# Latent products from one 384-column matmul, keys of two heads loaded in parts, and the last output rows in column halves

## The edit

The latent weights' high and low parts now lie side by side. Per slice of 128 inputs, one matmul of the high tokens against both (384 columns) and one of the low tokens against the high weights (192 columns) take the place of three of 192. ScalarE copies the first 192 columns, and VectorE adds the other 192 to them, at the place of `lat` in the script. The keys of stick-breaking heads 2 and 3 are loaded up to column 1720 (`TAIL_FROM`) with the store of value tile 14; head 2's remaining 344 columns go to a place of their own with tile 12, and head 3's to `h_hi` after the last value stores. Some small tiles share one place and some query semaphores are merged. In the output projection the last group's last four products are made for one half of the columns and then for the other, and the add, the squares, the scaling and the store of that group go by halves.

```diff
--- before.py
+++ after.py
-        lat_hi = sb("lat_hi", [P, KT, LAT_COLS], F32R)
-        lat_lo = sb("lat_lo", [P, KT, LAT_COLS], F32R)
+        lat_both = sb("lat_both", [P, KT, 2, LAT_COLS], F32R)
+        lat_hi, lat_lo = lat_both[:, :, 0], lat_both[:, :, 1]
...
         def latent_bank(j):
             n = key_tile(lat_tiles[j])[1]
-            return ps[0:n, 5 if second_bank(j) else 6, 0:P + DH]
+            return ps[0:n, 5 if second_bank(j) else 6, 0:2 * (P + DH)].rearrange("p (t c) -> p t c", t=2)
...
                 for d in range(KT):
-                    still = h_hi[:, d, c0:c0 + n], h_lo[:, d, c0:c0 + n]
-                    for i, (w, h) in enumerate(three_pass(lat_hi[:, d, 0:P + DH], lat_lo[:, d, 0:P + DH], *still)):
-                        ins = nc.tensor.matmul(latent_bank(j), h, w, start=d == 0 and i == 0, stop=d == KT - 1 and i == 2)
+                    nc.tensor.matmul(latent_bank(j), h_hi[:, d, c0:c0 + n], lat_both[:, d, :, 0:P + DH], start=d == 0,
+                                     stop=d == KT - 1, skip_group_check=True)
+                    ins = nc.tensor.matmul(latent_bank(j)[:, 0], h_lo[:, d, c0:c0 + n], lat_hi[:, d, 0:P + DH], start=False,
+                                           stop=d == KT - 1, skip_group_check=True)
                 ins.then_inc(lat_done, 1)
...
-                nc.scalar.activation(latr[0:n, j % 4, :], latent_bank(j), ACT.Copy).then_inc(raw_done, 1)
+                nc.scalar.activation(latr[0:n, j % 4, :], latent_bank(j)[:, 0], ACT.Copy).then_inc(half_done, 1)
...
+            def add_low_latent(j):
+                dve.wait_ge(half_done, j + 1)
+                at = latr[0:key_tile(lat_tiles[j])[1], j % 4, :]
+                nc.vector.tensor_tensor(at, latent_bank(j)[:, 1], at, ALU.add).then_inc(raw_done, 1)
...
+                elif what == "lat":
+                    add_low_latent(i)
...
+SPLIT_HEADS = (2, 3)
+TAIL_HEAD = 2
+TAIL_FROM = halves(*score_units(1)[-1])[1][1]
...
             load_stick_keys(sp, scr, 1, ki, early_in["kc_in"][1])
+            for part in range(2):
+                sp.dma_start(early_in["tail"][DH * part:DH * part + DH, :].bitcast(F32),
+                             scr["k_c"][part, TAIL_HEAD, :, TAIL_FROM:]).then_inc(early_in["kc_in"][TAIL_HEAD], 16)
         elif k == 13:
             sp.wait_ge(sel_st, 16 * GROUPS)
             for m in range(1, HEADS // 2):
                 load_query_pair(sp, scr["q_c"][1], early_in["queries"][1][m], m, early_in["q_in"][1][m])
         elif k == 14:
+            for h in SPLIT_HEADS:
+                load_stick_keys(sp, scr, h, h_hi[:, h, :], early_in["kc_in"][h], 0, TAIL_FROM)
             for m in (1, 2):
                 load_query_pair(sp, scr["q_c"][0], early_in["queries"][0][m], m, early_in["q_in"][0][m])
...
-def load_stick_keys(sp, scr, h, place, signal):
+def load_stick_keys(sp, scr, h, place, signal, a=0, b=NKEY):
 
     for part in range(2):
-        sp.dma_start(place[DH * part:DH * part + DH, :].bitcast(F32), scr["k_c"][part, h]).then_inc(signal, 16)
+        sp.dma_start(place[DH * part:DH * part + DH, a:b].bitcast(F32), scr["k_c"][part, h, :, a:b]).then_inc(signal, 16)
...
+    def head_keys(h, a, b):
+
+        if h == TAIL_HEAD and a >= TAIL_FROM:
+            return early_in["tail"][:, a - TAIL_FROM:b - TAIL_FROM]
+        return kc[h][:, a:b]
...
             seam.late_store(sp, n)
+        load_stick_keys(sp, scr, 3, kc[3], kc_in[3], TAIL_FROM)
         load_query_pair(sp, scr["q_c"][0], queries[0][3], 3, q_in[0][3])
-        load_stick_keys(sp, scr, 2, kc[2], kc_in[2])
         seam.wait_values_stored(sp)
...
-        for h in range(3, HEADS):
+        for h in range(4, HEADS):
...
-            pe.wait_ge(kc_in[h], 32)
-            pe.wait_ge(q_in[g][h // 2], 32)
+            pe.wait_ge(kc_in[h], 64 if h in SPLIT_HEADS else 32)
+            pe.wait_ge(q_in[g][h // 2], early_in["q_count"][g][h // 2])
             for half, a, b in halves(c0, c1):
                 for part in range(2):
-                    ins = nc.tensor.matmul(slot(u)[:, half, :], queries[g][h // 2][:, part, h % 2, :], kc[h][:, a:b], start=part == 0, stop=part == 1)
+                    ins = nc.tensor.matmul(slot(u)[:, half, :], queries[g][h // 2][:, part, h % 2, :], head_keys(h, a, b), start=part == 0, stop=part == 1)
...
-    products = [(k, 1) for k in EARLY_OUT] + [(k, g) for k in both for g in range(GROUPS)] + [(k, g) for g in range(GROUPS) for k in LAST]
+    ALL, LAST_G = tuple(range(HALVES)), GROUPS - 1
+    products = [(k, 1, ALL) for k in EARLY_OUT] + [(k, g, ALL) for k in both for g in range(GROUPS)] + [(k, g, ALL) for g in range(LAST_G) for k in LAST]
+    products += [(k, LAST_G, (c, )) for c in ALL for k in LAST]
+    pieces = [(g, ALL) for g in range(LAST_G)] + [(LAST_G, (c, )) for c in ALL]
...
+            for i, (g, cs) in enumerate(pieces):
+                at = columns(cs)
+                sp.wait_ge(scaled, i + 1)
+                sp.dma_start(out[P * g:P * g + P, at], res[:, g, at]).then_inc(out_st, 16)
+            sp.wait_ge(out_st, 16 * len(pieces))
...
+            for i, (g, cs) in enumerate(pieces):
+                at, whole = columns(cs), cs == ALL
+                act.wait_ge(added, i + 1)
+                nc.scalar.activation(junk[:, at], res[:, g, at], ACT.Square,
+                                     accum_out=ms[:, g:g + 1] if whole else part_ms[:, cs[0]:cs[0] + 1]).then_inc(sq_done, 1)
+                if not whole and cs[-1] < ALL[-1]:
+                    continue
...
+            for i, (g, cs) in enumerate(pieces):
+                at = columns(cs)
+                dve.wait_ge(mixed, i + 1)
+                nc.vector.tensor_tensor(res[:, g, at], ps[:, HALVES * g:HALVES * g + HALVES, :].rearrange("p a b -> p (a b)")[:, at],
+                                        xt[:, g, at], ALU.add).then_inc(added, 1)
+                if cs != ALL and cs[-1] < ALL[-1]:
+                    continue
+                dve.wait_ge(sq_done, i + 1)
                 m, y, a, b = ms[:, g:g + 1], inv[:, g:g + 1], tmp[:, g, 0:1], tmp[:, g, 1:2]
+                if cs != ALL:
+                    chain(nc.vector.tensor_tensor(m, part_ms[:, 0:1], part_ms[:, 1:2], ALU.add))
...
-                nc.vector.scalar_tensor_tensor(out=res[:, g, :], in0=res[:, g, :], scalar=y, in1=g_row[:],
-                                               op0=ALU.mult, op1=ALU.mult).then_inc(scaled, 1)
+                for some in [cs] if cs == ALL else [(c, ) for c in ALL]:
+                    now = columns(some)
+                    nc.vector.scalar_tensor_tensor(out=res[:, g, now], in0=res[:, g, now], scalar=y, in1=g_row[:, now],
+                                                   op0=ALU.mult, op1=ALU.mult).then_inc(scaled, 1)
```

More of the change, by code:

```diff
@@ L11 @@
+import math
 from collections import namedtuple
@@ L271, in project_tokens @@
         stored = [sem(f"stored{i}") for i in range(STAGES)]
-        lat_done, raw_done = sem("lat_done"), sem("raw_done")
+        lat_done, half_done, raw_done = sem("lat_done"), sem("half_done"), sem("raw_done")
         lsq_done, lms_done, lroot_done, lat_scaled = sem("lsq_done"), sem("lms_done"), sem("lroot_done"), sem("lat_scaled")
@@ L751 @@
                   "wait_products_taken wait_products_made wait_differences wait_values_stored")
+SMALL = 256
 PREVIOUS = 4
@@ L832, in keys_and_choice, with small @@
     w_hi, w_lo, stage, mask = (places[n] for n in ("w_hi", "w_lo", "stage", "mask"))
[L833 to L839, removed]
+    small_at = [0]
+    def small(*shape):
+        a, n = small_at[0], math.prod(shape)
+        small_at[0] += n
+        assert a + n <= SMALL
+        flat = places["small"][:, a:a + n]
+        return flat.rearrange("p (g n) -> p g n", g=shape[0]) if len(shape) == 2 else flat
+    pow2, ones, cand = small(ROUNDS), small(1), small(ROUNDS)
+    ext, wid = small(GROUPS, 8), small(GROUPS, ROUNDS)
+    mids, up = small(GROUPS, ROUNDS + 1), small(GROUPS, ROUNDS)
     keys_place = plain["ki"][:].bitcast(F16)
@@ L2190, in project_out @@
         ms = sb("ms", [P, GROUPS])
+        part_ms = sb("part_ms", [P, HALVES])
         root = sb("root", [P, GROUPS])
@@ L2200, in project_out, with columns @@
         block = ctx.enter_context(nc.Block())
+        def columns(cs):
+            return slice(BANK * cs[0], BANK * cs[-1] + BANK)
         @block.sync
@@ L2208, in _ @@
                     sp.dma_start(g_row[:], t["final_norm_g"].partition_broadcast(P)).then_inc(g_in, 16)
[L2209 to L2212, removed]
+            for i, (g, cs) in enumerate(pieces):
[3 more added lines that the diff above has]
+            sp.wait_ge(out_st, 16 * len(pieces))
         @block.tensor
         def _(pe):
-            for k, g in products:
+            for k, g, cs in products:
                 if k in LATE_OUT:
@@ L2220, in _ @@
                     pe.wait_ge(y_lo_done, 1)
```

(18 more changed lines are left out.)

## The computation

```python
h = rmsnorm(x, g_norm)                              # 16 meta tokens + 2048 frames, 1024 wide
proj = einsum('btd,de->bte', h, w_in)
(q_a, ckv, q_i, k_i, w_i, g_a, q_b, k_b, v_b, g_b, q_c, k_c, v_c, g_c) = split(proj)
ckv = rmsnorm(ckv, kv_norm_g)                       # 128 latent columns, k_i has 64
y_a = dsa_mixer(...)                                # top-256 keys by k_i scores, attention in ckv
y_b = swa_sink_mixer(...)
# stick breaking, 8 heads of 64:
z = einsum('bqhd,bshd->bhqs', q_c, k_c) * D_HEAD ** -0.5
sp = where(causal, softplus(z), 0.0)
a = exp(where(causal, z - cumsum(sp, reverse=True), -inf))
y_c = einsum('bhqs,bshd->bqhd', a, v_c)
out = rmsnorm(x + einsum('bte,ed->btd', concat(y_a, y_b, y_c gated by silu), w_out), final_norm_g)
```

## Where the time went without the edit

| what | before |
|---|---|
| time, median of 3 runs | 710.01 us |
| the profiled execution: its own time | 711.09 us |
| its span, slowest core (core 1) / all cores | 709.2 us / 696.2 to 709.2 us |
| TensorE busy over the span | 630.5 us (89%) |
| VectorE / ScalarE busy | 421.7 us (59%) / 342.7 us (48%) |
| TensorE busy, 140 to 150 us / 170 to 180 us | 10.00 of 10 us / 8.08 of 10 us |
| latent matmuls in 170 to 180 us (192 columns) | 49 in 5.51 us |
| 400-column matmuls of line 469, first start to last start | 59.98 to 62.56 us, 14 steps |
| ScalarE's takings of a batch's second latent (line 576) | at 165.29 and at 175.38 us |
| TensorE's waits around the first scores | 3.01 us for scaled latents (line 498), 4.68 us for `ki` (line 1072) |
| TensorE granted clock, 205 to 220 us / 452 to 460 us | 0.50 / 0.71 |

### One profiled run, no edit

How to read it: one execution, slowest core, us unless ns; L and a number is a source line. 1 busy time by engine, 2 the same in 40 slices (tenths; PEclk the granted TensorE clock), 3 DMA queues, 4 the chain that set the end, 5 groups by cost and what they waited for, 6 DMA issues and landing times. The chain is left out here.

```text
span 709.2 us, 11558 instructions; the slowest of 8 cores (696.2 to 709.2 us)
## 1 busy us (share of the span) xinstructions
PE 630.5 (89%) x4427; PEld 562.9 (79%) x4427; DVE 421.7 (59%) x706; ACT 342.7 (48%) x656; POOL 115.1 (16%) x96
## 2 busy tenths in 40 slices
PE   2878999988859999999999999699978989999895
PEld 1867999987748889998688888577766879898784
DVE  4563665657625734899999927286755345443344
ACT  4443564556645643144453124356655846557141
POOL 0241131200010220102105424020041411000000
PEclk9989899999977999999999999899999999999988
DMA  8869786425131362222225875999700200000071
GB/s 207 261 201 266 230 248 187 139 97 164 46 113 30 105 154 95 71 96 102 96 63 160 216 182 143 225 244 281 165 5 30 90 31 3 1 2 1 8 290 60
DMA packets 82052, 90.49 MB, mean 128 GB/s; under 512 B 8927, under 2 KB 69663, under 8 KB 80590
## 3 DMA queue, kind: packets, MB, share of 16 engines
q1 hardware_dynamic: 79582, 82.85, 41.6%
q0 software_dynamic: 2416, 6.91, 3.0%
HBM read 66.18 MB, written 22.50 MB: 125 GB/s over the span
## 5 line engine op out<-in xcount | busy, mean ns | idle before, releaser
L469 PE MATMUL p_ps<-h_hi 128*128 128x256 f32 (+1 forms) x240 | 72.3, 301 | 8.2 <-DVE p_stage L673 5.7
L469 PE MATMUL p_ps<-h_lo,h_hi 128*128 128x256 f32 (+1 forms) x240 | 70.9, 295 | 0.0
L469 PE MATMUL p_ps<-h_hi,h_lo 128*128 128x256 f32 (+1 forms) x240 | 70.2, 293 | 0.0
L1587 DVE TENSOR_TENSOR_SCAN m_rem<-m_rem,key_raw 128x1024 f32<-128x1024 f32 x16 | 37.8, 2362 | 44.1 <-ACT m_rem L1540 44.1
L984 PE MATMUL b_ps<-h_hi,m_w_hi 128*128 128x416 f32 (+1 forms) x160 | 56.5, 353 | 0.4 <-DVE m_stage L1210 0.4
L1163 DVE TENSOR_SCALAR_CACHE_REDUCE plain_ki<-plain_first_keys,b_mids 128x2064 f16<-128x2064 f32 x24 | 56.5, 2355 | 0.0
L984 PE MATMUL b_ps<-h_hi,m_w_lo 128*128 128x416 f32 (+1 forms) x160 | 56.3, 352 | 0.0
L984 PE MATMUL b_ps<-h_lo,m_w_hi 128*128 128x416 f32 (+1 forms) x160 | 56.3, 352 | 0.0
L469 PEld LDWEIGHTS p_ps<-h_hi 128*128 128x128 f32 x240 | 48.1, 201 | 9.2 <-issue 6.2
L984 PE MATMUL b_ps<-m_w_hi,h_hi 128*128 128x512 f32 (+1 forms) x136 | 53.3, 392 | 1.3 <-DVE m_stage L1210 1.3
L984 PE MATMUL b_ps<-m_w_lo,h_hi 128*128 128x512 f32 (+1 forms) x136 | 54.0, 397 | 0.0
(11 more groups left out here) (266 smaller groups left out, 1553.3 us busy)
## 6 DMA issues: line engine op xcount, KB each, us to landing
p_xt<-in_x SPq DMA_DIRECT2D x16, 512.0 KB, 6.4
plain_h_hi<-in_w_own SPq DMA_DIRECT2D x15, 512.0 KB, 6.9
plain_h_lo<-in_w_own SPq DMA_DIRECT2D x15, 512.0 KB, 7.4
s_k_c<-m_stage SPq DMA_DIRECT2D x32, 208.0 KB, 2.3
h_hi<-s_k_c SPq DMA_DIRECT2D x12, 516.0 KB, 16.3
key_raw<-in_w_key SPq DMA_DIRECT2D x8, 512.0 KB, 4.0
s_v_c<-plain_h_lo SPq DMA_DIRECT2D x16, 256.0 KB, 2.9
plain_h_lo<-s_v_c SPq DMA_DIRECT2D x16, 256.0 KB, 4.0
```

What stands on the lines that cost most here:

```text
L469: ins = nc.tensor.matmul(out, w, h, start=k == 0 and j == 0, stop=k == KT - 1 and j == 2)
L1587: nc.vector.tensor_tensor_scan(upper[:, ::-1], upper[:, ::-1], hidden[:, ::-1], 1.0, ALU.mult, ALU.max).then_inc(upper_done, 1)
```

## Forecast, written ahead of the run

It took TensorE to bound the latent stage beside the core's own products, and a ScalarE and VectorE loop the batches between. 710.0 + 3 (latents) - 6 (keys) - 1.2 (end) = 705.8 us, range 701.5 to 711.0 us.

## Measured

Slower: a run takes 0.74% more time than it did.

| | before | after the change |
|---|---|---|
| time, median of 4 runs | 710.19 us | 715.2 us |
| ratio to before | | 1.0074, 95% interval 1.0046 to 1.0102 |
| the profiled execution: its own time | 711.09 us | 715.32 us |
| its span, slowest core / all cores | 709.2 / 696.2 to 709.2 us | 713.5 (core 5) / 693.8 to 713.5 us |
| mean span of the eight cores | 703.3 us | 706.4 us |

A forecast was written before the change was run, and what follows sets the result against it.

The forecast's parts named there:

- three terms: Latent stage 3 us slower, head 2's keys net 6 us faster, end of the kernel 1.2 us faster.
- The latent stage: 3 us slower.: Latent stage: loses 6.6 us to the longer ScalarE and VectorE loop, saves 3.5 us of matmul steps.
- The longer loop: Latent batches: adds and second square after VectorE's normalising, 1.4 us more in four batches, 0.5 us in the last two.
- what the matmuls save: Latent slices: 0.34 to about 0.29 us each; near 2 us over earlier tiles, 1.5 us over the last four.
- Head 2's keys: the wait of 5.83 us goes, net 6 us faster.: Stick-breaking part: keys already there, 7 us gained from wait and clock, less 1 us for delayed value traffic.
- the 1 us put down for what the early loads delay: Before the value matmuls: 1.7 MB loaded sooner delay the last value stores and their differences, costing 1 us.
- the strongest way to the other side: Value matmuls: early loads turn the key wait into an equal difference wait, 712 us; slower overall had chance 0.13.
- 7 us for the wait and the clock behind it: Head 2's keys: TensorE's 5.83 us wait goes and its clock, 0.71 in the next 8 us, holds; 7 us gained.
- The end: 1.2 us faster.: Last output group: first half's add and square hide under the last matmuls, with a smaller last store; 1.2 us faster.

## Looking back

### Why the prediction was wrong

The forecast was 705.8 us, between 701.5 and 711.0 us; the time is 715.2 us. Of its three terms the last held, the loss of the first was less than half of what was measured, and of the second's gain of 6 us less than half came.

**The main cause of the slowdown** is VectorE's add of the low half of the latent products, and the signal that it now gives. With the latent part alone the kernel took 717.8 us (1.0% slower); with that part and no add, ScalarE's copy freeing the bank as before, it took 707.4 us (0.6% faster); the change without the latent part took 707.5 us (0.5% faster). In the latent stage the wider matmul saves 3.3 us (113.2 us with it and no add, 116.5 us with three matmuls in the otherwise changed kernel) and the add costs 11.0 us (124.3 against 113.2 us). A single add takes only 0.35 us and there are 17. About half of the 11.0 us is the bank that the add releases late; the rest, by the trace, is mostly the adds and the square behind them, in a loop of ScalarE and VectorE that sets the pace. No run moved the add to another place, so how much of this rest is its work and how much its place stays open.

**"The latent stage: 3 us slower."** It is 6.5 us slower than in the profiled execution of before (124.2 against 117.7 us, mean of the cores), and 7.7 us slower than with three matmuls in the otherwise changed kernel (116.5 us), whose cores did not have the reduced clock of that execution at 78 to 98 us. What the forecast lacked is a term for the bank. The semaphore which the add raises does two things: it tells ScalarE that the latent may be squared, and it tells TensorE that the bank is free. In batch 5 there is one bank for both latents, and VectorE has two normalisings of the next batch (2.48 us) and their statistics ahead of the add, so TensorE stood 5.02 us, where without the add it stood 1.47 us. The tile behind the wait then ran at the lower clock (granted 0.50 from 149 to 155 us): from its first matmul to ScalarE's copy it took 4.49 us, against 2.55 us without the add. Together, as the mean of the cores, this is 5.4 of the 11.0 us. With a second bank in that batch the stage took 4.9 us less. The forecast followed only the chain of the data, not the buffer's way back.

The longer loop was foreseen, at 1.4 us more in each of four batches and 0.5 us in each of the last two, 6.6 us in all. Measured against the run without the add, the three batches behind the bank wait are longer by 1.3, 1.5 and 2.1 us (11.4, 11.6 and 10.9 us between the first copies of successive batches, against 10.1, 10.1 and 8.8 us), and everything else by 0.7 us: 5.6 us. The later stretches of lower clock (0.83 over 10 us, at 180 to 200 us) don't explain the first two of these, since without the add core 1 had 0.83 from 160 to 170 us as well and its batches still took 10.09 us; their share in the third isn't isolated. On what the matmuls save the forecast was right: 3.5 us forecast, 3.3 us measured.

**"Head 2's keys: the wait of 5.83 us goes, net 6 us faster."** The wait for keys went, and TensorE waited elsewhere. To head 2's first score product it takes 29.4 us against 30.1, and only cores 2 and 6 gained more than 3 us; from there to the last score product it takes 62.8 against 64.8 us, so 2.8 us came in all (94.9 to 92.1 us). The step that failed is the 1 us put down for what the early loads delay. Four loads of 430 KB went into the queue ahead of the last previous-value loads; GpSimd waited 9.45 us for one of them, and its next instruction in order was the clearing of a small tile that ScalarE and then TensorE needed (3.83 us of wait). The early loads are what brings this wait: with the latent part alone, where the keys are loaded as before, TensorE waits at most 0.8 us for that tile, and without the latent part it waits 3.8 us in seven of eight cores. With only that clearing moved ahead of the value difference, the stretch to head 2's first product took 24.8 us in all cores. The forecast named the crowding of the value traffic as the strongest way to the other side, at 712 us, but expected it at the value products; it struck an unrelated instruction that merely stood behind.

The other figure of this step, 7 us for the wait and the clock behind it, was well sized. With the clearing moved, four of the eight cores waited neither for keys nor for the tile nor for differences, and took 87.6 us from the first to the last stick-breaking score product, against 94.9 us before: 7.3 us less. The 2 us that the changed kernel did win behind head 2's first product go with the clock: it was 0.96 or 0.97 there in every core before and 1.00 in every core after, since the lower clock (0.72 from 449 to 455 us in core 5) now follows the earlier wait and falls ahead of head 2.

**"The end: 1.2 us faster."** It is 1.2 us faster (7.5 against 8.7 us), in all cores.

**The sum.** The mean span of the cores grows by 3.1 us (703.3 to 706.4 us) and the slowest core's by 4.3 us, since core 5 waited another 3.7 us for output weights near the end; the medians give 5.0 us. The profiled execution of before had lost some time to its reduced clock, 1.2 us of it in the latent stage, and is itself 0.9 us above its median, so the profiles show less of the loss than the medians. The two parts measured apart, +1.0% for the latents and -0.5% for the rest, add up to the +0.74% of the whole within their intervals.

The Trainium skill, in "Perfetto Trace Analysis", section Optimization Strategy, says that a kernel can have regimes in which different engines are the most contended, and that one should look for what blocks inside each. The trace agrees: TensorE is busy 89% of the whole span but 8.08 of 10 us in the latent batches after the core's own products, where the loop of ScalarE and VectorE sets the pace and saved columns are worth nothing: a batch took 10.09 us with the cheaper matmuls and no add, as it did before.

### What to carry to other kernels

When work is moved to another engine, ask where in that engine's order it lands and everything that its semaphore releases: the next consumer, and the buffer on its way back to the producer. Adds of 0.35 us behind 2.5 us of unrelated work cost 11 us in a stage where the matmuls they enabled saved 3.3. When loads are moved forward, list what comes behind them in the queue and which engine, taking its instructions in order, would hold up something unrelated while it waits for that.

### What the runs showed of the hardware

- Matmul steps in a row, each with a weight load of 128 columns, at the full clock (2.4 GHz): 0.11 us for 192 columns, 0.18 us for 400, and 0.29 us for the pair of 384 and 192 columns. Half the columns don't take half the time, so the pair of 576 columns takes 0.05 us less than three steps of 192. The Trainium skill, in "TensorE: Matmul & The Clock Gate", section Back-to-back issue gap, gives N / 2.4 + 2.5 ns for an isolated matmul, and says that in a stream of weight loads and matmuls both set the spacing, measured there at about 81 ns for 128 columns and 131 ns for 512. By the isolated formula the pair would take 245 ns, and by the figures of the stream at most 262 ns, twice that of 512 columns (both estimates from that page). The trace has 290 ns for the pair, longer than either, and the measurement decides here; the 0.11 us for 192 columns lies between the page's two figures.
- TensorE's clock fell around single waits: with 5.02 us of standing that ended at 151.28 us the grant was 0.50 from 149 to 155 us, which is the lower of its two levels (1.2 and 2.4 GHz), and with 3.83 us that ended at 448.84 us it was 0.51 from 449 to 452 us. With a wait of 1.47 us at the first place instead (the run without the add) the grant was 1.00 from 150 to 160 us. At the lower level the pair of 384 and 192 columns took 0.54 us instead of 0.29 (151.89 to 152.43 us, core 5 of the changed kernel).
- Two loads of 430 KB per head, four in all, delayed a load of 256 KB issued 7.5 us after the first of them: GpSimd could begin on its data at 445.96 us, 9.1 us after the issue of 436.84 us, where it began 3.1 us after the issue of the same load before (430.13 and 433.25 us), and the median of such loads before was 4.0 us.
